# Delta rule: a tile's first products in two halves by bank pairs, the preceding pair's right-hand side and solve between two tiles

## The diff under test

The 32 products of a tile are reordered: the two matrices of one mask go to banks 0 and 1 (one for each of two head halves), the two of the other mask to banks 2 and 3. Each half has its own signals, and VectorE copies a half when its 16 products are done. The next tile's first half waits for the first half's copies only. In the list of items, `rhs` of the preceding pair's first tile now stands between the two fronts, and its `solve` behind the second; the other fillers move up by one or two places, and level 0 has none.

```diff
@@ schedule
-                items += [("front", n) for n in pair]
+                items += [("front", pair[0])]
+                if len(pair) == 2:
+                    items += [fill.pop(0)] if fill else []
+                    items += [("front", pair[1])]
+                    items += [fill.pop(0)] if fill else []
                 for lv in range(6, -1, -1) if len(pair) == 2 else (6, 5, 4):
                     items += [("join_a", n, lv) for n in pair]
                     items += [fill.pop(0)] if fill else []
@@ TensorE, front
-                        pe.wait_ge(S("rw_mats"), n)
-                        pe.wait_ge(S("rw_nat"), n)
                         if rw_before("join_b", item):
                             pe.wait_ge(S("rw_xx"), rw_before("join_b", item))
-                    for a in range(2):
-                        for ty, (lhs, rhs) in enumerate(((rwAH, rwKQ), (rwK, rwKQ), (rwAH, rwR), (rwK, rwR))):
-                            for c in range(2):
-                                rws = slice(64 * c, 64 * c + 64)
-                                ins = pe.matmul(ps[0:r, 2 * a + c, ty * P:ty * P + r], lhs[rws, a, cols],
-                                                rhs[rws, a, cols], start=True, stop=True, skip_group_check=True)
-                    ins.then_inc(S("rw_mp"), 1)
+                    for y, rhs in enumerate((rwKQ, rwR)):
+                        if n >= 1:
+                            pe.wait_ge(S("rw_mats"), 2 * (n - 1) + y + 1)
+                        for a in range(2):
+                            for ty, lhs in enumerate((rwAH, rwK)):
+                                for c in range(2):
+                                    rws = slice(64 * c, 64 * c + 64)
+                                    oc = (2 * a + ty) * P
+                                    ins = pe.matmul(ps[0:r, 2 * y + c, oc:oc + r], lhs[rws, a, cols],
+                                                    rhs[rws, a, cols], start=True, stop=True, skip_group_check=True)
+                        ins.then_inc(S("rw_mp"), 1)
+                    if n >= 1:
+                        pe.wait_ge(S("rw_nat"), n)
@@ VectorE, front
-                    dve.wait_ge(S("rw_mp"), n + 1)
-                    for ty in range(4):
-                        mask = ((upper8 if smp else upper) if ty < 2 else (upper8_eq if smp else upper_eq))
-                        ins = dve.copy_predicated(rw_mats[0:r, sl, ty, :, 0:r],
-                                                  mask[0:r, 0:r].bitcast(U32).unsqueeze(1).broadcast_to([r, H, r]),
-                                                  ps[0:r, 0:H, ty * P:ty * P + r])
-                    ins.then_inc(S("rw_mats"), 1)
+                    for y in range(2):
+                        dve.wait_ge(S("rw_mp"), 2 * n + y + 1)
+                        mask = ((upper8 if smp else upper) if y == 0 else (upper8_eq if smp else upper_eq))
+                        for ty in range(2):
+                            ins = dve.copy_predicated(rw_mats[0:r, sl, 2 * y + ty, :, 0:r]
+                                                      .rearrange("p (a c) t -> p a c t", c=2),
+                                                      mask[0:r, 0:r].bitcast(U32).unsqueeze(1).unsqueeze(1)
+                                                      .broadcast_to([r, 2, 2, r]),
+                                                      ps[0:r, 2 * y:2 * y + 2, :].rearrange(
+                                                          "p c (a y t) -> p y a c t", a=2, y=2)[:, ty, :, :, 0:r])
+                        ins.then_inc(S("rw_mats"), 1)
@@ the other waits on rw_mats count halves (GpSimd's front: 2 * n + 2; level 6: 2 * min(...); fin: 2 * NT)
```

More of the change, by code:

```diff
@@ L1870, in rw_gpsimd @@
                     pairs += 1
-                    pool.wait_ge(S("rw_mats"), n + 1)
+                    pool.wait_ge(S("rw_mats"), 2 * n + 2)
                     if n >= 4:
@@ L2032, in rw_tensor @@
                     pe.wait_ge(S("rw_S"), NT - 1)
-                    pe.wait_ge(S("rw_mats"), NT)
+                    pe.wait_ge(S("rw_mats"), 2 * NT)
                     for a in range(2):
@@ L2040, in rw_tensor @@
                         pe.wait_ge(S("rw_nat"), min(NT, (n // 2) * 2 + 2))
-                        pe.wait_ge(S("rw_mats"), min(NT, (n // 2) * 2 + 2))
+                        pe.wait_ge(S("rw_mats"), 2 * min(NT, (n // 2) * 2 + 2))
                     elif lv == 5:
```

## What the kernel has to compute

```python
def step(S, inp):
    r_t, w_t, k_t, v_t, kk_t, a_t = inp
    sa = jnp.einsum('bhij,bhj->bhi', S, -kk_t)
    S = S * w_t[:, :, None, :] + sa[..., None] * (kk_t * a_t)[:, :, None, :] + v_t[..., None] * k_t[:, :, None, :]
    return S, jnp.einsum('bhij,bhj->bhi', S, r_t)
S, y = lax.scan(step, s0, (tm(r), tm(decay), tm(k), tm(v), tm(kk), tm(a)))
```

## Baseline

| what | us |
|---|---|
| median of 3 runs (lowest, highest) | 2032.21 (2030.31, 2037.22) |
| the profiled execution, its span | 2034.71, 2033.1 |
| TensorE busy in the span | 1829.5 (90%) |
| VectorE, ScalarE, GpSimd busy | 821.2, 613.5, 397.4 |
| stretch 890 to 935: TensorE, VectorE, ScalarE busy | 36.38, 16.38, 12.04 of 45.00 |
| stretch 935 to 980: the same | 37.70, 15.47, 11.62 of 45.00 |

### Profiler output for the unedited kernel

One profiled execution on the slowest core, in us unless ns is written; L12 is line 12 of the kernel. 1 busy time (PEld: TensorE's weight loads), 2 busy tenths in 40 slices (PEclk: granted clock), 3 DMA queues, 4 the chain that ended last, 5 costly groups with the idle time before them and its releaser, 6 DMA issues.

```text
span 2033.1 us, 33897 instructions
## 1 busy us (share of the span) xinstructions
PE 1829.5 (90%) x13839; PEld 1529.4 (75%) x13839; DVE 821.2 (40%) x1320; ACT 613.5 (30%) x1421; POOL 397.4 (20%) x606
## 2 busy tenths in 40 slices
PE   4999999999756798688887996999999999999996
PEld 4999999844435675477784444999999999999995
DVE  7111111165438673733321445333444444443336
ACT  3111111265446565422221222222222222222223
POOL 6400021388244555210010001000000000000004
PEclk9999999999887655688876997999999999999998
DMA  5111121200551111000003201111111111111102
GB/s 152 54 42 33 52 89 53 77 16 1 155 157 33 32 29 30 1 2 2 2 2 126 62 26 52 42 42 41 41 41 41 55 48 41 41 45 58 41 21 88
DMA packets 103829, 100.07 MB, mean 49 GB/s; under 512 B 15522, under 2 KB 89906, under 8 KB 103714
## 3 DMA queue, kind: packets, MB, share of 16 engines
q1 hardware_dynamic: 91266, 81.15, 13.4%
q0 software_dynamic: 6720, 17.11, 2.9%
q10 hardware_dynamic: 5728, 0.19, 0.2%
HBM read 85.78 MB, written 12.65 MB: 48 GB/s over the span
## 4 chain that ended last, share of the span: by engine, by line
PE 52%; DVE 4%; ACT 1%; issue 1%; DMA 0%; POOLq 0%; POOL 0%; DVEq 0%; SPq 0%; ACTq 0%
PE ps L416 12%; PE ps L418 12%; PE ps L417 12%; PE ps L2410 6%; PE ps L2055 1%; PE ps L1981 1%; DVE arena L2164 1%; PE ps L2076 1%; PE ps L2072 1%; DVE arena L2584 1%; PE ps L2503 1%; PE ps L2502 1%; PE ps L2108 1%; PE ps L2128 0%; PE ps L2097 0%
## 5 line engine op out<-in xcount | busy, mean ns | idle before, releaser
L416 PE MATMUL ps<-h_split,w_split 128*128 128x384 f32 (+1 forms) x768 | 251.5, 327 | 3.4 <-DVE w_split L2565 3.4
L418 PE MATMUL ps<-h_split,w_split 128*128 128x384 f32 (+1 forms) x768 | 251.4, 327 | 0.0
L417 PE MATMUL ps<-h_split,w_split 128*128 128x384 f32 (+1 forms) x768 | 251.3, 327 | 0.0
L2595 DVE TENSOR_TENSOR arena<-arena,ps 128x1024 f32<-128x1024 f32 x144 | 175.6, 1220 | 148.7 <-PE ps L418 139.8
L418 PE MATMUL ps<-w_split,u_split 128*128 128x512 f32 x512 | 199.4, 389 | 0.0
L417 PE MATMUL ps<-w_split,u_split 128*128 128x512 f32 x512 | 199.3, 389 | 0.0
L416 PE MATMUL ps<-w_split,u_split 128*128 128x512 f32 x512 | 199.2, 389 | 0.0
L2625 POOL TENSOR_TENSOR arena<-arena 128x1024 f32<-128x1024 f32 (+1 forms) x9 | 22.3, 2482 | 761.2 <-DVE arena L2584 761.2
L2573 DVE TENSOR_TENSOR u_split<-above_u_split,u_split 128x384 fp32r<-128x384 f32 (+1 forms) x96 | 49.4, 515 | 297.1 <-ACT above_u_split L2546 297.1
L2525 ACT ACTIVATE w_split<-below_w_split 128x1024 fp32r<-128x1024 f32 x64 | 64.1, 1048 | 324.9 <-PE ps L418 307.5
L416 PEld LDWEIGHTS ps<-h_split,w_split 128*128 128x128 f32 x768 | 145.2, 189 | 4.2 <-issue 3.6
(11 more groups left out here) (389 smaller groups left out, 3636.7 us busy)
## 6 DMA issues: line engine op xcount, KB each, us to landing
below_w_split<-in_w_up SPq DMA_DIRECT2D x32, 512.0 KB, 4.9
below_w_split<-in_w_down SPq DMA_DIRECT2D x32, 512.0 KB, 3.9
w_raw<-in_w_in SPq DMA_DIRECT2D x27, 512.0 KB, 3.9
arena<-in_x_prompt SPq DMA_DIRECT2D x16, 512.0 KB, 3.8
arena<-in_cache_sb_k SPq DMA_DIRECT2D x64, 128.0 KB, 2.7
arena<-in_cache_sb_v POOLq DMA_DIRECT2D x64, 128.0 KB, 2.8
nat_scratch<-nat_stage POOLq DMA_DIRECT2D x32, 128.0 KB, 2.0
arena<-nat_scratch SPq DMA_DIRECT2D x16, 256.0 KB, 2.8
```

Source lines behind the costliest of these rows:

```text
L416: pe.matmul(out, w_hi, x_hi, start=first, stop=False)
L417: pe.matmul(out, w_hi, x_lo, start=False, stop=False)
L418: return pe.matmul(out, w_lo, x_hi, start=False, stop=last)
L2595: dve.tensor_tensor(y, y, p, ALU.add).then_inc(S("dn_out"), 1)
```

## A guess before measuring

TensorE, busy most of the delta rule, was the engine to watch: 11.8 us from three pairs and about 3 from the first, less some tenths a pair at level 0, gave about 13 us: 2019 us, range 2010 to 2029.

## Timing with the edit

The edit saved 1.4% of the run time.

The changed kernel took 2009.88 us (median of 4 runs, 2006.35 to 2016.38) beside 2034.72 us for the kernel before (4 runs): a ratio of 0.9863, 95% interval 0.9839 to 0.9887. That is 24.8 us less, about twice the 13 us forecast and just outside the range.

The account below looks back on a forecast made before the run.

Parts of the forecast that it names:

- The waits that go: TensorE's waits at the second front, level 6 and the solve, 1.52, 1.95 and 0.47 us a pair, should all go.
- The idle time of three pairs: Three pairs with a predecessor save 3.9 us each, 11.8 in all; level 0 loses its filler, a few tenths a pair.
- The first pair: No filler there; its 8.1 us wait is mostly the preparation ending; about 3 us expected from the earlier start.
- The outputs: They move up one or two levels; the wait behind an output's normalisation, 1.96 us, should stay about as long.
- way to a slower kernel: Output ahead of level 5's masked copy on VectorE: some 4 us more per output, ending near 2041 us; slower 0.05.
- No work is removed ... about 13 us: Over the delta-rule stage only waits go; the stage runs alone, so its saving reaches the end: about 13 us.

Follow-up runs that it names:

- the three kernels with halves: Changed kernel, 2009.88 us; changed kernel with the old list of items, 2020.44 us; changed kernel with remaining waits filled by extra products, 2005.50 us.
- the three with whole fronts: Kernel before, 2034.72 and 2038.01 us; that kernel with the new list of items, 2022.46 us; that kernel with waits filled by extra products, 2025.16 us.
- the six kernels: Before, 2034.72 us; changed, 2009.88; halves alone, 2020.44; new order alone, 2022.46; before with waits filled, 2025.16; changed with waits filled, 2005.50.

## Looking back

### Why the forecast of 13 us was half of the gain

The stage makes, for each tile, a front (32 first products, which VectorE copies under a mask), then an inverse over levels 6 to 0; tiles go in pairs, and the preceding pair's right-hand side, solve and outputs stand between. The main cause of the gain is two terms. TensorE waited 11.8 us less in the delta-rule stage (46.6 to 34.8 us of idle time), and its granted clock, which fell to half a little behind such waits, was low for less time: the same instructions were busy for 190.5 us in place of 205.8, which is 15.4 less. Together the stage went from 252.4 to 225.3 us, and the kernel from 2034.72 to 2009.88 us.

- **The waits that go: right.** The forecast named the waits for VectorE's four masked copies, 1.52 us between the two fronts and 1.95 at level 6, and 0.47 us before the solve. After the change the first is gone, the second is 0.25 to 0.33 us, and the third remains only at two solves of the last pair, whose list of items is the same.
- **The idle time of three pairs: right in size.** 3.9 us a pair were forecast, less some tenths; 3.6, 3.6 and 3.5 us were measured (9.17 to 5.59, 9.25 to 5.66, 9.25 to 5.78). Two small misses offset each other, which is luck: level 6 kept 0.25 to 0.33 us, and the wait behind the first output fell by 0.47. The last pair, at which the forecast put nothing, waits 0.7 us more.
- **The first pair: oversized in waits.** About 3 us were forecast, 1.8 came: the wait for the first masked copies went from 8.07 to 6.58 us, and level 6 there now waits 0.96 us for ScalarE's copies, 1.29 before for VectorE's. VectorE's preparation, right behind which the copies start, ends as late as before (the copies start 10.3 us into the stage in both kernels); only the second half of the four copies (2.58 us) is no longer waited for.
- **The outputs: right.** An output's normalisation holds the levels about as long as before: 1.49 us in place of 1.96 for a pair's first output, 1.96 in place of 1.95 for its second. The forecast's way to a slower kernel was that a whole normalisation ahead of level 5's masked copy would delay the levels by some 4 us more at each output. It is there in the trace as the new 1.49 us; it replaced the old wait and did not add to it.
- **"No work is removed ... about 13 us": the step that failed.** The sum held only idle time and took busy time as fixed, so the clock's term stood at nothing without a reason. The trace of the kernel before already showed otherwise: in its third pair a first front's 32 products took 3.79 us at a granted clock of 0.50 and the second front's 2.06 at 1.00, and level 6 took 1.94 us where it takes 1.15 at the full clock. That term measured 15.4 us: 3.3, 1.3, 3.5, 3.6 and 3.6 over the five pairs. The 3.3 of the first pair came in each of the three kernels with halves (33.4 or 33.5 us busy, 36.8 to 37.9 in the three with whole fronts). The last 3.6 cannot be put down to the edit: that pair is almost unchanged by it, and over the six kernels its busy time lay anywhere from 39.4 to 43.7 us.

That filling these waits raises the clock is shown by a run. With the old order, every wait left in the program, and 66 products of no use put where TensorE would wait, the kernel took 2025.16 us beside 2038.01 (ratio 0.9928, 0.9908 to 0.9949), and the granted clock of the three pairs went from 0.90 or 0.91 to between 0.96 and 1.00. That kernel has the old order of products, and a front's 32 products take 2.06 us at the full clock in either order, so the order itself gave nothing. The Trainium skill ("TensorE: Matmul & The Clock Gate", section "A second HAM failure mode: psum-queue depth-cycling") tells of a kernel that idles for short moments between groups of matmuls as it cycles through PSUM banks, and whose clock swings between its two levels; the traces here agree, with falls to 0.50 behind waits of about 2 us in a stage that is 82% busy.

Each part of the change alone gave over half by the medians: the halves with the old order 17.6 us, the new order of items, with all four copies still ahead of the next tile's products, 15.6 us (by the stages of one profile each, 19.0 and 9.9 of 27.1). Which is larger is not shown: the intervals of their ratios, 0.9877 to 0.9934 and 0.9902 to 0.9947, overlap. The two parts overlap in idle time: 8.1 and 5.7 us alone, 11.8 together, since the earlier copies and the fillers cover the same waits.

What stays open is where the remaining fall of the clock lands. In the changed kernel it follows the wait of 1.95 us behind the second output; with that wait filled it came at the next pair's front, and the stage of one execution was no shorter (226.3 beside 225.3 us) though 8.6 us less of it was idle. So the clock does not follow the sum of idle time alone. With the halves alone, three pairs of the same instructions had clocks of 0.94, 0.88 and 0.94 in one execution, and took 46.5, 49.2 and 46.7 us. So the clock term can be bounded from rows, but these runs give no rule that would place each fall. In the third pair before, the stretches at 0.50 to 0.57 held 9.4 us of busy time; at the ratio of 3.79 to 2.06 us the full clock would give back about 4 us of it, an estimate, so the term lay between nothing and about 4 us a pair.

### What to carry to other kernels

When a change shortens waits of the engine that bounds a stage, read the granted clock and the mean duration of one instruction behind those waits as well: a group that takes 3.79 us in one place and 2.06 in another has a second term to give. Sum idle time and busy time apart, pair by pair; here the second was at least as large as the first. Splitting a group by banks so that its emptying starts half way, and moving independent work into the gap, cover the same waits: each alone may give over half of the gain.

### What the runs showed of the hardware

Work of no use made the kernel faster: 66 products of 128 x 128 in the waits of the kernel before took 12.9 us off its median of 2038.01. A fall of the clock lasted from 3.5 us (949.63 to 953.15 us at 0.52) to about 6 (936.0 to 942.15 at 0.50 or 0.51, in the kernel before), and it could begin behind a wait and not with it: a wait of 1.95 us ended at 934.30, the clock was full up to 936.0, and half from there. These falls came in pairs in which no wait was over 2.03 us and TensorE was 82% busy.
